# Front phase: activations turned by a product with the diagonal of inverse norms, then scaled and shifted in one operation by ScalarE or VectorE

### Which function is being tuned?

```python
def rms_norm(x, g):
    xf = x.astype(jnp.float32)
    y = xf * lax.rsqrt(jnp.mean(xf * xf, axis=-1, keepdims=True) + EPS)
    return (y * g.astype(jnp.float32)).astype(x.dtype)

def modulate(h, shift, scale):
    return h * (1 + scale) + shift
...
        h_lat = modulate(rms_norm(x_lat, norm1_g[l]), m_lat[0], m_lat[1])
        h_ctx = modulate(rms_norm(x_ctx, norm1_g[l]), m_ctx[0], m_ctx[1])
        y_ctx, y_lat = mixer(h_ctx, h_lat, w_in[l], conv_w[l], a_log[l], dt_bias[l],
                             gdn_norm_g[l], hgrn_norm_g[l], lower_bounds[l], w_out[l], need_ctx)
```

### What was edited?

The transpose becomes a float32 product of the token tile with its diagonal of inverse norms, so that the bank already holds normalised values; the spread and its matrix of ones go away, and the first product of a block waits for the diagonals, which now have two sets of buffers. The copy to SBUF goes away as well: one operation reads the bank, multiplies by the gain and adds the shift, on ScalarE for k = 1, 4 and 6 and on VectorE for the other five. The high part is then a plain copy with rounding (ScalarE), the low part a plain difference (VectorE), issued two slices later instead of one. The ring of copies (12 buffers) is gone, and the ring `ur` has 8 buffers instead of 3. A bank of PSUM is free when it has been scaled. Loads, squares, roots and the order of blocks stay.

```diff
@@ -108,7 +108,7 @@
 
 def phase_front(nc, e):
 
-    RING, UR = 12, 3
+    UR = 8
     BLOCKS = [(2, 8, M_XSHIFT)] + [(4, 0, M_SHIFT1)] * NB
     T0 = [0, 2, 6, 10, 14]
     NT = 18
@@ -122,10 +122,9 @@
         rows, crow = sb("n_rows", [P, P]), sb("n_crow", [16, P])
         tmp, tmp2 = sb("n_tmp", [P, 8]), sb("n_tmp2", [P, 8])
         xa = sb("n_x", [P, 4, 2, TB])
-        xt = sb("n_xt", [P, RING, TB])
         ur = sb("n_u", [P, UR, TB])
         junk = sb("n_junk", [P, D])
-        diag = sb("n_diag", [P, 4, P])
+        diag = sb("n_diag", [P, 2, 4, P])
         ss, rs = sb("n_ss", [P, NT]), sb("n_rs", [P, NT])
         mp = ctx.enter_context(nc.psum_tensor("n_mp", [P, 4, 512], F32))
         pt = ctx.enter_context(nc.psum_tensor("n_pt", [P, 3, 512], F32))
@@ -147,9 +146,17 @@
         chain, fchain, lbe = sem("chain"), sem("fchain"), sem("lbe")
         wm_used, mrow_act, mrow_dve, mod_turned, mod_ready = (
             sem("wm_used"), sem("mrow_a"), sem("mrow_d"), sem("m_turned"), sem("mod"))
-        sq_act, sq_dve, root, inv, diag_ready, bc_ready = (
-            sem("sq_a"), sem("sq_d"), sem("root"), sem("inv"), sem("diag"), sem("bc"))
-        turned, copied, u_ready, hi_ready, lo_ready = sem("turned"), sem("copied"), sem("u"), sem("hi"), sem("lo")
+        sq_act, sq_dve, root, inv, diag_ready = sem("sq_a"), sem("sq_d"), sem("root"), sem("inv"), sem("diag")
+        turned, u_act, u_dve, hi_ready, lo_ready = sem("turned"), sem("u_a"), sem("u_d"), sem("hi"), sem("lo")
+        BY_ACT = (1, 4, 6)
+
+        def by_act(g):
+            return g % KT in BY_ACT
+
+        def scaled(eng, g):
+
+            acts = sum(by_act(x) for x in range(g + 1))
+            eng.wait_ge(u_act if by_act(g) else u_dve, acts if by_act(g) else g + 1 - acts)
 
         wmod = e.w_mod[0].rearrange("(k p) n -> p k n", p=P)
 
@@ -217,21 +224,15 @@
                 def turn(b, k):
                     g = 8 * b + k
                     if g >= 3:
-                        pe.wait_ge(copied, g - 2)
+                        scaled(pe, g - 3)
+                    if k == 0:
+                        pe.wait_ge(diag_ready, b + 1)
                     for a in range(BLOCKS[b][0]):
                         if k == 0:
                             tile_in(pe, b, a)
-                        last = nc.tensor.transpose(pt[:, g % 3, a * P:(a + 1) * P],
-                                                   x_tile(b, a)[:, k // 4, k % 4 * P:(k % 4 + 1) * P], e.ident)
+                        last = nc.tensor.matmul(pt[:, g % 3, a * P:(a + 1) * P], x_tile(b, a)[:, k // 4, k % 4 * P:(k % 4 + 1) * P],
+                                                diag[:, b % 2, a, :], start=True, stop=True)
                     last.then_inc(turned, 1)
-
-                def spread(b):
-                    pe.wait_ge(diag_ready, b + 1)
-                    if b >= 2:
-                        pe.wait_ge(u_ready, 8 * (b - 1))
-                    for a in range(BLOCKS[b][0]):
-                        last = nc.tensor.matmul(mp[:, b % 2, a * P:(a + 1) * P], e.ones, diag[:, a, :], start=True, stop=True)
-                    last.then_inc(bc_ready, 1)
 
                 pe.wait_ge(const_in, 16)
                 pe.wait_ge(crow_in, 32)
@@ -250,13 +251,10 @@
                     last = nc.tensor.transpose(cc[:, C_MOD + 2 * s:C_MOD + 2 * s + 2],
                                                mrow[:, s // 4, s % 4 * P:(s % 4 + 1) * P], e.ident[0:2, 0:2])
                 last.then_inc(mod_turned, 1)
-                spread(0)
                 for k in range(3, KT):
                     turn(0, k)
                 for b in range(1, 1 + NB):
-                    turn(b, 0)
-                    spread(b)
-                    for k in range(1, KT):
+                    for k in range(KT):
                         turn(b, k)
 
             @block.scalar
@@ -296,19 +294,23 @@
                         act.wait_ge(sq_dve, sq_counts(b)[1])
                     nc.scalar.activation(rs[:, t:t + n], ss[:, t:t + n], ACT.Sqrt, bias=e.eps[:, :], scale=1.0 / D).then_inc(root, 1)
 
-                def copy(b, k):
-                    g, n = 8 * b + k, BLOCKS[b][0] * P
+                def scale(b, k):
+                    g = 8 * b + k
+                    nt, g0, s0 = BLOCKS[b]
                     act.wait_ge(turned, g + 1)
-                    if g >= RING:
-                        act.wait_ge(u_ready, g - RING + 1)
-                    nc.scalar.activation(xt[:, g % RING, 0:n], pt[:, g % 3, 0:n], ACT.Copy).then_inc(copied, 1)
+                    act.wait_ge(mod_ready, 1)
+                    if g < 2:
+                        act.wait_ge(sq_dve, 1)
+                    if g >= UR:
+                        act.wait_ge(lo_ready, g - UR + 1)
+                    nc.scalar.activation(ur[:, g % UR, 0:nt * P], pt[:, g % 3, 0:nt * P], ACT.Identity,
+                                         scale=e.gain[:, g0 + k:g0 + k + 1], bias=e.mod[:, s0 + k:s0 + k + 1]).then_inc(u_act, 1)
 
                 def high(b, k):
                     g = 8 * b + k
-                    nt, g0, s0 = BLOCKS[b]
-                    act.wait_ge(u_ready, g + 1)
-                    nc.scalar.activation(e.h_hi[b][:, k, :], ur[:, g % UR, 0:nt * P], ACT.Identity,
-                                         bias=e.mod[:, s0 + k:s0 + k + 1]).then_inc(hi_ready, 1)
+                    n = BLOCKS[b][0] * P
+                    scaled(act, g)
+                    nc.scalar.activation(e.h_hi[b][:, k, :], ur[:, g % UR, 0:n], ACT.Copy).then_inc(hi_ready, 1)
 
                 for a in range(2):
                     square(0, a)
@@ -320,8 +322,8 @@
                 nc.scalar.activation(mrow[:, 0:2, :], mp[0:2, 0:2, :], ACT.Copy).then_inc(mrow_act, 1)
                 for b in range(1 + NB):
                     for k in range(KT + 1):
-                        if k < KT:
-                            copy(b, k)
+                        if k < KT and by_act(k):
+                            scale(b, k)
                         if k >= 1:
                             high(b, k - 1)
                         if 1 <= b < NB and 3 <= k < 6:
@@ -368,33 +370,29 @@
                     dve.wait_ge(root, b + 1)
                     dve.reciprocal(rs[:, t:t + n], rs[:, t:t + n]).then_inc(inv, 1)
                     dve.wait_ge(inv, b + 1)
-                    if b:
-                        dve.wait_ge(bc_ready, b)
+                    if b >= 2:
+                        dve.wait_ge(turned, 8 * (b - 1))
                     for a in range(n):
-                        last = dve.tensor_scalar(diag[:, a, :], e.ident, rs[:, t + a:t + a + 1], None, ALU.mult)
+                        last = dve.tensor_scalar(diag[:, b % 2, a, :], e.ident, rs[:, t + a:t + a + 1], None, ALU.mult)
                     last.then_inc(diag_ready, 1)
 
                 def scale(b, k):
                     g = 8 * b + k
                     nt, g0, s0 = BLOCKS[b]
-                    n = nt * P
-                    dve.wait_ge(copied, g + 1)
-                    if k == 0:
-                        dve.wait_ge(bc_ready, b + 1)
-                    if g == 0:
+                    dve.wait_ge(turned, g + 1)
+                    if g < 2:
                         dve.wait_ge(sq_dve, 1)
                     if g >= UR:
                         dve.wait_ge(lo_ready, g - UR + 1)
-                    dve.scalar_tensor_tensor(ur[:, g % UR, 0:n], xt[:, g % RING, 0:n], e.gain[:, g0 + k:g0 + k + 1],
-                                             mp[:, b % 2, 0:n], ALU.mult, ALU.mult).then_inc(u_ready, 1)
+                    dve.tensor_scalar(ur[:, g % UR, 0:nt * P], pt[:, g % 3, 0:nt * P], e.gain[:, g0 + k:g0 + k + 1],
+                                      e.mod[:, s0 + k:s0 + k + 1], ALU.mult, ALU.add).then_inc(u_dve, 1)
 
                 def low(b, k):
                     g = 8 * b + k
-                    nt, g0, s0 = BLOCKS[b]
-                    n = nt * P
+                    n = BLOCKS[b][0] * P
                     dve.wait_ge(hi_ready, g + 1)
-                    dve.scalar_tensor_tensor(e.h_lo[b][:, k, :], ur[:, g % UR, 0:n], e.mod[:, s0 + k:s0 + k + 1],
-                                             e.h_hi[b][:, k, :].bitcast(F32), ALU.add, ALU.subtract).then_inc(lo_ready, 1)
+                    dve.tensor_tensor(e.h_lo[b][:, k, :], ur[:, g % UR, 0:n], e.h_hi[b][:, k, :].bitcast(F32),
+                                      ALU.subtract).then_inc(lo_ready, 1)
 
                 inverse(0)
                 square(1)
@@ -412,11 +410,11 @@
                 last.then_inc(mod_ready, 1)
                 dve.wait_ge(mod_ready, 1)
                 for b in range(1 + NB):
-                    for k in range(KT + 1):
-                        if k < KT:
+                    for k in range(KT + 2):
+                        if k < KT and not by_act(k):
                             scale(b, k)
-                        if k >= 1:
-                            low(b, k - 1)
```

(2 more changed lines are left out.)

### What did one profiled run look like?

One profiled execution on the slowest core, in us unless ns is written; L12 is line 12 of the kernel. 1 busy time (PEld: TensorE's weight loads), 2 busy tenths in 40 slices (PEclk: granted clock), 3 DMA queues, 4 the chain that ended last, 5 costly groups with the idle time before them and its releaser, 6 DMA issues. The chain is left out here.

```text
span 3579.5 us, 114352 instructions
## 1 busy us (share of the span) xinstructions
PE 3203.2 (89%) x48821; PEld 2699.5 (75%) x48821; DVE 2013.9 (56%) x3220; ACT 1529.6 (43%) x2344; POOL 1704.8 (48%) x1366
## 2 busy tenths in 40 slices
PE   6899999999987999976666659999999999999998
PEld 3577888888867999966555548778878878787877
DVE  5588510111006777757766676655565565757585
ACT  5666422333213444424544336654454552323243
POOL 0311323333015666627765285456646657656564
PEclk8899999999999999988989779999999999999999
DMA  5133533354223444444332666665565575646453
GB/s 210 51 71 77 106 95 94 96 148 134 71 91 110 145 147 145 144 126 124 109 103 91 239 216 216 238 203 194 201 221 200 195 266 189 237 170 230 178 219 120
DMA packets 458244, 556.59 MB, mean 155 GB/s; under 512 B 120980, under 2 KB 384504, under 8 KB 433528
## 3 DMA queue, kind: packets, MB, share of 16 engines
q1 hardware_dynamic: 431408, 513.19, 44.8%
q10 hardware_dynamic: 20968, 23.28, 1.9%
q0 software_dynamic: 5632, 16.78, 1.6%
HBM read 355.21 MB, written 197.97 MB: 155 GB/s over the span
## 5 line engine op out<-in xcount | busy, mean ns | idle before, releaser
L3241 PE MATMUL o_pg<-o_t_hi,o_s_hi 128*128 128x512 f32 x2016 | 791.8, 393 | 51.4 <-ACT o_part L3288 14.3
L3243 PE MATMUL o_pg<-o_t_lo,o_s_hi 128*128 128x512 f32 x2016 | 788.3, 391 | 0.0
L3244 PE MATMUL o_pg<-o_t_hi,o_s_lo 128*128 128x512 f32 x2016 | 788.0, 391 | 0.0
L601 PE MATMUL p_pg<-h_hi,p_whi 128*128 128x512 f32 (+1 forms) x1344 | 516.2, 384 | 0.0
L601 PE MATMUL p_pg<-h_lo,p_whi 128*128 128x512 f32 (+1 forms) x1344 | 503.6, 375 | 0.0
L601 PE MATMUL p_pg<-h_hi,p_wlo 128*128 128x512 f32 (+1 forms) x1344 | 503.5, 375 | 0.0
L3241 PEld LDWEIGHTS o_pg<-o_t_hi,o_s_hi 128*128 128x128 f32 x2016 | 380.5, 189 | 141.4 <-DVE o_s_lo L3448 39.4
L3244 PEld LDWEIGHTS o_pg<-o_t_hi,o_s_lo 128*128 128x128 f32 x2016 | 380.8, 189 | 80.4
L3243 PEld LDWEIGHTS o_pg<-o_t_lo,o_s_hi 128*128 128x128 f32 x2016 | 380.8, 189 | 78.1
L3448 DVE TENSOR_TENSOR o_s_lo<-o_raw,o_s_hi 128x512 fp32r<-128x512 f32 x288 | 267.4, 931 | 197.7 <-ACT o_s_hi L3277 197.4
L601 PEld LDWEIGHTS p_pg<-h_hi,p_whi 128*128 128x128 f32 x1344 | 253.8, 189 | 51.0 <-issue 6.3
(11 more groups left out here) (355 smaller groups left out, 6472.4 us busy)
## 6 DMA issues: line engine op xcount, KB each, us to landing
o_raw<-in_w_mlp SPq DMA_DIRECT2D x32, 1024.0 KB, 5.9
scr_f<-o_xf SPq DMA_DIRECT2D x64, 512.0 KB, 7.6
o_raw<-scr_f SPq DMA_DIRECT2D x32, 1024.0 KB, 5.3
scr_w<-o_pre SPq DMA_DIRECT2D x16, 1792.0 KB, 6.6
o_t_raw<-scr_w SPq DMA_DIRECT2D x28, 1024.0 KB, 5.1
o_xf<-scr_x SPq DMA_DIRECT2D x22, 1024.0 KB, 7.6
p_raw<-in_w_in SPq DMA_DIRECT2D x38, 512.0 KB, 5.9
g_kqa<-scr_kqv SPq DMA_DIRECT2D x72, 256.0 KB, 3.0
```

The costliest lines, as they stand in the source:

```text
L601: last = nc.tensor.matmul(pg[0:m, bank, 0:n], w[:, q, k, 0:m], h[bank][:, k, :], start=(k == 0 and j == 0), stop=(k == KT - 1 and j == 2))
L3241: nc.tensor.matmul(out, s_hi[:, q, k, :], t_hi[:, q, k, :], start=(not more and k == 0), stop=False, skip_group_check=more)
L3243: nc.tensor.matmul(out, s_hi[:, q, k, :], t_lo[:, q, k, :], start=False, stop=False, skip_group_check=more)
L3244: last = nc.tensor.matmul(out, s_lo[:, q, k, :], t_hi[:, q, k, :], start=False, stop=(k == 3), skip_group_check=more)
```

### What were the times without the change?

| | before |
|---|---|
| median of three runs | 3579.7 us (3577.99 to 3584.48) |
| profiled execution: own time, span | 3581.32 us, 3579.5 us |
| busy over the span: PE, DVE, ACT, POOL | 89%, 56%, 43%, 48% |
| mean granted TensorE clock | 0.957 |
| last instruction of the front on VectorE ends | 108.7 us after the span begins |

### What did the forecast say?

The front was taken to be bound by a loop through all engines, not memory or TensorE. Saving 2.0 us per block, 6 us over three turns, plus about 1 us each for context and last block, gave 8 us: 3571.5 us, range 3565 to 3578.

### Did it help?

The kernel now needs 0.50% less time.

The changed kernel took 3564.89 us (median; 3563.18 to 3566.06) against 3578.98 us of the kernel before on the same chip: ratio 0.9950, 95% interval 0.9936 to 0.9964. Timed again later beside more executions of before, it took 3560.58 us against 3577.31 us: ratio 0.9948, interval 0.9933 to 0.9964. The forecast was 3571.5 us with a range of 3565 to 3578.

What follows compares the result with a forecast made beforehand.

Steps and rivals of the forecast that it cites:

- what the front saves should reach the end whole: End of the front: the projection begins when the front ends, so all 8 us saved should show in the total.
- the sum: Front: 2.0 us per block, 6 us for three loop turns, about 1 us each for context and last block: 8 us.
- The turn of the loop: Front, block to block: 16.0 us before; ScalarE's 3.6 us less 1.6 us given back leaves 2.0 us saved.
- 3.6 us from ScalarE: Front, per block: eight copies go (4.7 us), high parts get cheaper (1.1 us), three scalings come in (2.2 us).
- what the slow first products give back: Start of a block: two products cost some 3.6 us before ScalarE's first scaling, against about 2 us: 1.6 us back.
- the 2 us put for the old wait: Start of a block before the change: about 2 us for the spread ahead of ScalarE's first work.
- The half clock: Start of a block: TensorE rests while norms finish, so the first two products cost some 3.6 us.
- The context block and the last block: Front, outside the three loop turns: about 1 us saved in each.
- The forecast's other side: Front: TensorE's clock stays at half, eight slices and the wait exceed the turn by about 1 us: 3583 us; slower, chance 0.06.

### Why was the forecast too small?

**The main cause.** The gain has two parts. One was meant: the front, from the last modulation product to the projection, became 9.4 us shorter (71.6 to 62.2 us; 9.0 us in a second pair of profiles). The other was not: phases behind the front, whose code is the same in both kernels, became shorter too. By the medians that part was 4.7 us in the first timing (14.1 less 9.4) and 7.7 us in the second (16.7 less 9.0). The change made TensorE's instruction stream in the front longer (108 matmuls and as many weight loads), which moved the borders of the 16 KB blocks in which instructions are fetched to other places in all that follows. The chunk phase, which goes over the chunks of the second recurrence, took 3.6 us less in one pair of profiles and 9.2 us in the other, and TensorE's pauses at these borders fell there from 64.2 to 44.5 us; the first recurrence with the context took 2.1 us less. Lengthening the stream of the old kernel by 107 idle transposes, with the work left as it was, made it 6.3 us faster (ratio 0.9976, interval 0.9965 to 0.9988) at an unchanged front; 1.5 to 2 us of that lie in the projection, right behind the transposes.

**The step that failed** is "what the front saves should reach the end whole", as the whole of the forecast: the sum held 8 us from the front and put every later phase at nothing, without a reason. The sentence itself holds: delaying the end of the front by 9.0 us cost 9.1 us against the first timing of the changed kernel, 7.3 us when each is set against the old kernel timed beside it, and executions of one kernel spread over more than 12 us. But the phases behind the front did not take the same time: in two profiles each the chunk phase took 370.5 and 374.6 us before, 366.9 and 365.4 us after. An earlier start is not the reason: the kernel with the delayed end began the projection about when the old one did and was still faster (ratio 0.9983, interval 0.9972 to 0.9994), with a chunk phase of 361.3 us. The length of the stream is: besides the control with idle transposes, with 48928 or 48929 matmuls in the program that phase took 361 to 367 us in five profiles, with 48821 or 48965 it took 370 to 375 us in three.

**How the length of the stream acts** can be read from the traces. In the chunk phase TensorE's waits that no engine ends, summed over the lines, fell from 68.0 us to 48.2 us with the change and to 39.9 us with the idle transposes. They are for the most part waits for instructions: one of the queues that fetch instructions brings 72 blocks of 16 KB in that phase in every profile, about 256 instructions each, and many of TensorE's pauses end 1.2 to 1.6 us behind a landing. In the three profiles with a long chunk phase 37 to 41 pauses, 60.5 to 64.2 us, ended there, in the five with a short one 25 to 36 pauses, 31.5 to 45.2 us. Nearly all of them stand at one instruction of every 256, and this place moves as the stream is shifted: number 239 in the old kernel, 25 with 214 TensorE instructions more in the front (the change, and the idle transposes), 209 with 286 more (the kernel with idle products ahead of a block). So the same number of blocks is fetched, and where their borders fall in the code sets how long TensorE stands still at them; why the border at 25 costs less than those at 239 and 209 was not looked into. The phase gains less than these waits lose, because other waits grow: with the idle transposes the one for ScalarE's `b_kdt` grew from 6.6 to 19.6 us. The Trainium skill (Runtime: NRT & Kernel Launch, section "Instruction fetch mechanics") says that instructions are fetched in blocks ahead of execution and that a taken branch to a block that is not held stalls until it is fetched. The traces agree in the blocks; a branch is not the reason here, since TensorE's code in this phase has none. What shortened the first recurrence, where TensorE does run a loop, was not followed. Two of the three long chunk phases also had a lower granted clock (0.85 and 0.86 against 0.88), so a part of their length may be the clock.

**The turn of the loop**, from one block to the next, was forecast 2.0 us shorter and became 2.6, 2.0 and 2.2 us shorter. That the product with ones, which spread the norms, was not the cost is shown: with the new product alone and the copies kept, a turn took 16.9 us, longer than the old 16.0 us. But two terms of the sum were off and cancelled, so that the right size is partly luck. The forecast took 3.6 us from ScalarE. From its restart in a block to the next block the time fell from 13.06 to 10.21 us, by 2.85 us, and only half of that is ScalarE's: up to the root of the next block's norms it saved 1.47 us (9.75 to 8.28), because only six of the eight copies and high parts lie ahead of the root, and because its scaling measured 0.77 and its rounding copy 0.62 us where 0.72 and 0.585 had been put. The other 1.38 us lie behind the root and were not in the sum: VectorE began the reciprocal 1.89 us after the root had ended before, and 0.45 us after, since it now has one low part to do ahead of it instead of two low parts and a scaling. No run separates these two halves. The Trainium skill (ScalarE: Activation LUTs, section "What ACT_TABLE_LOAD costs") gives some 93 ns for each operand that ScalarE reads per partition; the trace agrees, 0.719 us with a shift and 0.620 us as a plain copy, 0.585 us for the copy from PSUM and 0.768 us with scale and shift. The second term was what the slow first products give back: 1.6 us were put, but ScalarE's wait at the start of a block grew only from 2.96 to 3.63 us, by 0.7 us, because the 2 us put for the old wait were VectorE's (2.16 us), not ScalarE's.

**The half clock** was right as a price: the first two products of a block delay ScalarE by 3.63 us (3.6 forecast) at a clock of 0.55, after 4.88 us in which TensorE ran nothing. With idle products in that pause the clock at the start of the block was 1.00, the delay 2.06 us, a turn 12.26 us and the front 5.5 us shorter. The kernel as a whole took 3570.81 us (ratio to before 0.9974), no less than the changed kernel's 3560.6 to 3564.9 us: the 36 matmuls more than in the changed kernel moved the stream again. In the profile its chunk phase was 372.7 us, 5.8 us longer than in the changed kernel, which is half of what was lost outside the front; the other half lies in several places and has no control of its own.

**The context block and the last block** gave 1.0 us (as forecast) and 1.6 us (1 forecast), from the trace. Another 1.1 to 1.6 us came in the projection, not in the sum: it took 937.9 us instead of 939.0 to 939.5, and TensorE had rested 4.35 us ahead of it instead of 7.20. That the shorter rest is the reason fits the other profiles (937.5 and 937.7 us after rests of 3.17 and 4.35 us, 938.9 and 939.3 us after 13.44 and 6.41 us), but no run changes the rest alone. The forecast's other side, a clock that stays at half, did not occur: within a block the clock rose to 1.00 after the first two products.

### What carries over to other kernels?

Where two engines make the operands of a block and also the norms of the next, look for the engine that runs without a pause from its restart to the root, and take work from that one. Look also at what the other engine has to finish behind the root before it can use it: here each was worth about 1.4 us a block. Removing a visible wait elsewhere (the spread) bought nothing alone. When a change adds or removes many instructions, measure the later phases too, above all those with many short instructions: a control with the same number of idle instructions tells a gain of the change from one of the shift. And a stage whose TensorE rests between blocks pays its first products at half clock, so idle products in the rest can shorten that stage (here by 5.5 us); whether the total gains has to be timed, and here it did not.

### What was not expected of the hardware?

107 idle transposes in the front made a phase more than 1400 us later run 364.9 us instead of 370.5 to 374.6 us, with the same 72 blocks of instructions fetched in it: TensorE's pauses that end 1.2 to 1.6 us behind the landing of such a block fell from 64.2 to 32.6 us, and moved from number 239 to number 25 of every 256 instructions, by exactly the shift. The spread of whole executions (3572.59 to 3585.24 us for one kernel) was nearly as wide as the effect of the change; a stretch of the trace, like the front, repeated within 0.4 us and settled what the totals could not. A scaling and shift on VectorE took 0.807 us for 512 elements per partition from PSUM, while an operation of the same kind on 576 elements within SBUF took 0.460 us in the trace of before:

```profile
L853 DVE TENSOR_SCALAR p_y<-p_y 128x576 f32<-128x576 f32 x1 | 0.5, 460 | 1.8 <-ACT p_y L728 1.8
```

The Trainium skill (VectorE: DVE Perf Modes, section "Why PSUM operands drop a tier") says that a float32 operand in PSUM holds VectorE to its slowest rate; these two times agree with it. They do not isolate it, since the first reads a gain and a shift for each partition and the second has constants.
